# Squares of the projected q and k in attention: from ScalarE, one turn after their copy, to GpSimd in the turn of the copy

## What was changed

The Square on ScalarE, in the turn after the copy, is taken out. GpSimd multiplies the copied tile by itself, in the turn of the copy, ahead of any transfer that it issues in that turn. The tiles, the semaphores and the waits are the same.

```diff
         def pool_turn(pool, t):
+            for kind, h, u in fill.get(t, []):
+                if kind == "mm":
+                    n = 8 * h + u
+                    pool.wait_ge(s_qf, n + 1)
+                    if n >= 3:
+                        pool.wait_ge(s_pst, n - 2)
+                    pool.tensor_tensor(psqb[n % 3][:], qfb[n % 4][:], qfb[n % 4][:], ALU.mult).then_inc(s_psq, 1)
             if t >= 0 and t % 36 == 0 and 2 <= t // 36 + 2 < H:
@@ act_turn
                     act.activation(plrb[n % 3][:], plrb[n % 3][:], AF.Exp, scale=-0.5).then_inc(s_plr, 1)
-            for kind, h, u in fill.get(t - 1, []):
-                if kind == "mm":
-                    n = 8 * h + u
-                    act.wait_ge(s_qf, n + 1)
-                    if n >= 3:
-                        act.wait_ge(s_pst, n - 2)
-                    act.activation(psqb[n % 3][:], qfb[n % 4][:], AF.Square).then_inc(s_psq, 1)
             if t - 3 in block_of:
```

## What the kernel has to compute

```python
def rmsnorm(x):
    xf = x.astype(jnp.float32)
    return (xf * lax.rsqrt(jnp.mean(xf * xf, axis=-1, keepdims=True) + EPS)).astype(x.dtype)

def diff_attention(q, k, v, rel_table, q_g, k_g, lam, lam_init, sub_g):
    # q, k: (B,S,H,2,d) ; v: (B,S,H,2d)       S = 2048, H = 8, d = 64
    q = rmsnorm(q) * q_g
    k = rmsnorm(k) * k_g
    ...
        logits = jnp.einsum('bqhmd,bkhmd->bhmqk', qb, kb).astype(jnp.float32) * scale
        logits = logits + bias[None, :, None]
        p = jax.nn.softmax(logits, axis=-1)
        attn = p[:, :, 0] - lam * p[:, :, 1]
        outs.append(jnp.einsum('bhqk,bkhe->bqhe', attn.astype(vb.dtype), vb))
```

## Baseline

| | |
|---|---|
| time, median of 3 | 1915.64 us (1913.93 to 1915.9) |
| profiled execution: its own time | 1916.26 us |
| its span, slowest core | 1914.7 us |
| spans of the cores | 1906.2 to 1914.7 us |
| PE busy over the span | 1812.6 us (95%) |
| VectorE busy | 1174.2 us (61%) |
| ScalarE busy | 761.1 us (40%) |
| GpSimd busy | 127.1 us (7%) |
| 870 to 970 us (attention): PE, VectorE, ScalarE, GpSimd busy | 94.59, 67.27, 82.47, 1.07 us |

### Profiler output for the unedited kernel

The page is one execution under the profiler, slowest core; times in us unless marked ns, Lnnn a source line. Parts: engine busy times, 40 slices in busy tenths (PEclk is TensorE's granted clock), DMA queues, the critical chain, the costliest instruction groups (busy, mean ns, idle before and its releaser), DMA issues.

```text
span 1914.7 us, 36084 instructions; the slowest of 8 cores (1906.2 to 1914.7 us)
## 1 busy us (share of the span) xinstructions
PE 1812.6 (95%) x11492; PEld 891.0 (47%) x11492; DVE 1174.2 (61%) x2537; ACT 761.1 (40%) x1173; POOL 127.1 (7%) x175
## 2 busy tenths in 40 slices
PE   3599999999999999989999999999999999999998
PEld 1234444444434444455556555554444444444443
DVE  0567788878653782256666666664443666666666
ACT  5411111111185443678888888871146111111110
POOL 2000000000043110000000000000025000000000
PEclk7799999999999999999999999999999999999999
DMA  9955433371253040031100011106203112211104
GB/s 241 169 98 88 72 56 56 56 121 34 67 169 76 1 78 1 1 62 19 19 18 2 19 19 24 24 2 175 46 33 67 34 34 37 59 38 34 34 1 176
DMA packets 19809, 112.83 MB, mean 59 GB/s; under 512 B 2952, under 2 KB 4016, under 8 KB 11568
## 3 DMA queue, kind: packets, MB, share of 16 engines
q0 software_dynamic: 11184, 82.84, 23.6%
q1 hardware_dynamic: 8448, 27.69, 4.1%
HBM read 168.18 MB, written 16.78 MB: 97 GB/s over the span
## 4 chain that ended last, share of the span: by engine, by line
PE 83%; ACT 6%; issue 4%; DMA 3%; DVE 3%; POOL 0%; another core or an unknown queue 0%; ACTq 0%; DVEq 0%; POOLq 0%
PE psum L833 16%; PE psum L827 16%; PE psum L847 15%; PE psum L1004 5%; PE psum L1062 5%; PE psum L1038 4%; DMA arena<-wblob 3%; PE psum L1125 3%; PE psum L936 3%; PE psum L901 3%; PE psum L930 3%; ACT arena L1275 3%; PE psum L986 3%; PE psum L882 3%; PE psum L1108 2%
## 5 line engine op out<-in xcount | busy, mean ns | idle before, releaser
L1417 DVE SCALAR_TENSOR_TENSOR arena<-psum,arena 128x512 f32<-128x512 f32 x704 | 478.0, 742 | 0.4 <-PE psum L847 0.3
L1218 ACT ACTIVATE arena<-psum 128x512 f32<-128x512 f32 x176 | 104.9, 596 | 745.1 <-PE psum L827 745.1
L827 PE MATMUL psum<-arena 128*128 128x512 bf16 x1408 | 338.7, 383 | 16.8 <-ACT arena L1198 6.6
L847 PE MATMUL psum<-arena 128*128 128x512 bf16 x1408 | 335.9, 379 | 2.5 <-ACT arena L1171 0.9
L833 PE MATMUL psum<-arena 128*128 128x512 bf16 x1408 | 333.8, 380 | 0.0
L1275 ACT ACTIVATE arena<-psum 128x1024 bf16<-128x1024 f32 (+1 forms) x288 | 273.3, 975 | 76.6 <-PE psum L1038 74.3
L1406 DVE TENSOR_TENSOR arena<-arena,psum 128x512 bf16<-128x512 f32 x176 | 121.0, 688 | 289.7 <-PE psum L833 245.9
L827 PEld LDWEIGHTS psum<-arena 128*128 128x128 bf16 x1408 | 138.7, 99 | 189.9 <-issue 29.6
L847 PEld LDWEIGHTS psum<-arena 128*128 128x128 bf16 x1408 | 135.4, 98 | 175.5 <-issue 17.7
L833 PEld LDWEIGHTS psum<-arena 128*128 128x128 bf16 x1408 | 137.9, 98 | 166.4 <-issue 1.5
L1062 PE MATMUL psum<-arena 128*128 128x129 bf16 x2176 | 175.4, 220 | 2.2 <-DVE arena L1529 0.7
(11 more groups left out here) (118 smaller groups left out, 1737.0 us busy)
## 6 DMA issues: line engine op xcount, KB each, us to landing
arena<-wblob POOLq DMA_DIRECT2D x33, 1024.0 KB, 18.9
arena<-wblob POOLq DMA_DIRECT2D x21, 1536.0 KB, 12.8
arena<-xT POOLq DMA_DIRECT2D x4, 2048.0 KB, 20.0
xspill<-arena SPq DMA_DIRECT2D x4, 2048.0 KB, 7.0
arena<-xspill SPq DMA_DIRECT2D x4, 2048.0 KB, 20.1
outT<-arena SPq DMA_DIRECT2D x32, 256.0 KB, 2.4
arena<-wblob POOLq DMA_DIRECT2D x8, 768.0 KB, 7.3
arena<-ebscr SPq DMA_DIRECT2D x128, 4.0 KB
```

The costliest lines, as they stand in the source:

```text
L827: mm = pe.matmul(psum[:, j, :], wg[:, kc, j * 128:(j + 1) * 128], hb[T][:, kc, :], start=(kc == 0), stop=(kc == NCH - 1))
L847: mm = pe.matmul(psum[:, bank, :], wd[:, jj, d * 128:(d + 1) * 128], hid[:, jj, :], start=(jj == 0), stop=(jj == 1))
L1218: act.activation(fr[f].sg[key[2]][:], psum[:, key[2], :], AF.Silu).then_inc(s_silu[f], 1)
L1417: dve.scalar_tensor_tensor(xb[T][:, d, :], psum[:, fbank[f][("down", i, d)], :], ffn_hg[f][:, d:d + 1], xb[T][:, d, :], ALU.mult, ALU.add) ...
```

## Expected

TensorE was taken to bound the attention stage, with ScalarE second. From 1915.6 us the forecast subtracted 8 to 9 us for the removed Squares, with no cost term, giving 1907 us, range 1897 to 1915 us.

## On the chip

Run time stayed within half a per cent, down by 0.35%.

| | before | with the change |
|---|---|---|
| time, median | 1913.93 us | 1907.32 us |
| ratio, 95% interval | | 0.9965 [0.9954, 0.9976] |
| span of the profiled execution, slowest core | 1914.7 us | 1907.5 us |

The change gains 0.35%, about 6.6 us. Some executions run with one die at a lower clock and take longer; the ratios leave these out, the medians do not. In the kernel after, the lines between the two edits lie 7 further on (the scores are L1045, the values L1069, the transposes L1087, the Exp L1282); VectorE's lines, behind both, keep their numbers. The Squares of the earlier trace rows have no line any more.

The account below looks back on a forecast made before the run.

Parts of the forecast that it names:

- The limit: Attention: TensorE bounds the stage, waiting 14.5 us in 34 waits for the Exp; ScalarE is the second limit.
- The gain of the relief: ScalarE in attention: removing 64 Squares, about 40 us of its work, counts about 10 us; 8 to 9 us taken.
- The path TensorE sees is then only shorter: Attention: GpSimd's longer products are ready before the row sums, three to seven turns later, so nothing lengthens TensorE's path.
- ready in time: Row sums read a square three to seven turns after its copy, turns lasting a microsecond or more; the product suffices.
- The forecast's own way to the other side: GpSimd memory traffic slows VectorE by 41 us, a quarter reaching TensorE: about 1924 us; slower by over 0.2%: chance 0.11.
- The product's price: GpSimd in attention: 64 products at 1.27 us, from a 128x512 f32 row, about 82 us on an engine only issuing transfers.

## Afterwards

### Why the prediction was right in its time and wrong in its sum

The main cause: taking 64 Squares of 0.62 us off ScalarE shortens the attention by 16 to 17 us, and reading 64 tiles with GpSimd gives 9 to 10 us of that back, because each product can hold up VectorE instructions that read two inputs from SBUF, the on-chip memory of the tiles, and TensorE waits for these. The numbers: from its first score to its last the attention took 466.2 us before, 459.4 us with the change, 449.0 us with ScalarE relieved and no products after the third, 450.1 us with the products replaced by writes of the same tiles, and 474.6 us with the products and ScalarE's Square both there. The ratios of the whole times to the kernel before were 0.9965 with the change and, in the same order, 0.9931, 0.9929 and 1.0051.

- **The limit was named rightly.** The forecast said that TensorE waits for the Exp and that the Square pushes it late. The wait fell from 14.5 to 7.7 us when the Square left, and stood at 13.5 us when the Square was put back beside the product.
- **The gain of the relief was mis-sized.** The forecast took 8 to 9 us: the Square's pieces in a 50 us stretch of the chain of waits, 1.09 us, scaled to the stage (about 10 us), and kept below the 14.5 us of all waits for the Exp. Relief alone is 13 to 16 us of the whole time, by ratio and by median. The 50 us were not typical. Over the whole attention, 815 to 1285 us of the same trace, the Square (L1294) owns 3.1% of the chain, 14.6 us (3.1 to 3.3% on the eight cores), and that is near what removing it gave:

```profile
by line: PE psum L1062 20.1%; PE psum L1004 17.5%; PE psum L1038 14.6%; ACT arena L1275 10.6%; issue 10.3%; PE psum L1018 7.8%; PE psum L986 3.3%; ACT arena L1294 3.1%; PE psum L1011 2.5%; PE psum L1080 1.5%; DVE arena L1541 1.0%; ACT arena
```

Nor did the waits for the Exp bound the gain: without products they fell by 6.6 us, the wait for the transposes' copy by 1.7 us and that for the Ln by 1.9 us. The rest of the gain stands in no list of waits.

- **"The path TensorE sees is then only shorter" was the step that failed.** The product was ready in time, as forecast: TensorE never waits for GpSimd. But the path went through VectorE too. TensorE got 11.9 us of new waits, 7.1 us for VectorE's combination of a finished block of queries and 4.8 us for the input of the transposes, and both vanish when GpSimd does not read.
- **The forecast's own way to the other side is what happened, in part.** It supposed that VectorE might lose half of the products' time, 41 us, with a quarter coming through. VectorE lost 22.9 us. What came through is 6.5 to 7 us by the ratios of whole times and 9 to 10 us by the length of the attention: three to five tenths. It should have been a term of the sum, with a size, and not only a rival outside it.
- **So 1907 us came out right because errors cancelled.** The relief was larger than forecast by 5 to 8 us, and the give-back, of which the sum had none, took that away and a little more. The forecast gain was 8 to 9 us, the measured one 6.6 us; the time still met, because the sum started at 1915.6 us and the kernel before measured 1913.93 us beside the change. That is luck in the number.
- **The product's price** was taken from a row of 1.27 us; it took 1.08 us. What the runs show of its cost comes from the times when it runs beside VectorE; a shorter product was not tried.

What the named waits of TensorE do not show: with the change all its waits for ScalarE and VectorE fell by only 2.5 us (by hand from the two lists, 23.1 to 20.6 us, leaving out one of 2.3 us that is in both), while the time fell by 6.6 us. The list tells which wait belongs to which cause; the size is taken from the measured times and from the length of the attention.

The Trainium skill, page "SBUF — State Buffer", sections "Who interferes with whom" and "Summary: rules for kernel authors", states that a VectorE instruction with two inputs in SBUF contends with a GpSimd instruction that reads it, not with one that only writes it, and that the one issued second fully blocks. The traces agree where VectorE came second: 34 instructions stretched past the product's end, 22.9 us, beside products; none beside the memsets; none among those with an input in psum. By that rule the give-back belongs in the sum. Where the product came second, these runs show little: all 64 took 1.03 to 1.18 us.

### What to carry to other kernels

Before work goes to an idle GpSimd, list what VectorE runs in the microsecond after the work becomes ready: two-input instructions on SBUF tiles waited here for the product's end, those with an input in psum did not (34 of the first were stretched, none of the second), and the hold-up cost time where such an instruction, or one behind it, feeds TensorE. When a wait is named for a line that is not longer than before, look at what stands before that line on its engine. Sum an instruction's pieces in the chain of waits over the whole stage and not over a stretch of it: 50 us read as 10 us for the Square, the whole attention as 14.6 us, and removing it gave 13 to 16 us.

### What the runs showed of the hardware

A VectorE instruction caught by a GpSimd product does not slow down in proportion: L1573, the VectorE line that writes the input of the transposes, takes 347 ns as a rule and up to 1126 ns when a product of about 1.08 us has begun just before it, and like the other short ones it ends 0.15 us after the product. A memset of the same tile by GpSimd, 0.52 us of writing, held up nothing. Costs on two engines added up here rather than hiding each other: the products lengthen the attention by 9.3 to 10.4 us with ScalarE relieved and by 8.4 us with ScalarE loaded; on the whole time that is 0.34 to 0.36% and 0.51% by the ratios, the latter with an interval of [0.33, 0.69]%.
